# Five refillable places for expert weights in a two-layer hybrid decoder trunk, expert loop written out

**Trace summary.** One profiled execution on the slowest core, in us unless ns is written; L12 is line 12 of the kernel. 1 busy time (PEld: TensorE's weight loads), 2 busy tenths in 40 slices (PEclk: granted clock), 3 DMA queues, 4 the chain that ended last, 5 costly groups with the idle time before them and its releaser, 6 DMA issues.

```text
span 989.9 us, 15097 instructions
## 1 busy us (share of the span) xinstructions
PE 869.2 (88%) x4958; PEld 506.1 (51%) x4958; DVE 294.5 (30%) x833; ACT 266.7 (27%) x702; POOL 75.8 (8%) x80
## 2 busy tenths in 40 slices
PE   4999989898998888886699998989899888888767
PEld 2754875564544444443374577657454443444333
DVE  2037864343111111112204776434411111111102
ACT  3133561212222222222203435321222222222110
POOL 0180000040000000000008000003100000000000
PEclk9999979999999999999799996998999999999899
DMA  8972300537999999997228230025499999999451
GB/s 248 314 220 85 129 1 1 205 136 269 362 422 421 423 421 422 423 374 250 88 85 244 85 127 2 1 112 228 166 349 417 422 423 420 422 422 421 182 215 42
DMA packets 64453, 247.48 MB, mean 250 GB/s; under 512 B 22537, under 2 KB 24809, under 8 KB 39060
## 3 DMA queue, kind: packets, MB, share of 16 engines
q1 hardware_dynamic: 63132, 242.45, 62.6%
q0 software_dynamic: 704, 2.77, 1.0%
q10 hardware_dynamic: 568, 1.65, 0.5%
HBM read 245.79 MB, written 2.63 MB: 251 GB/s over the span
## 4 chain that ended last, share of the span: by engine, by line
PE 62%; DMA 24%; DVE 6%; issue 3%; ACT 2%; SPq 1%; ACTq 0%; DVEq 0%
DMA ring<-in_moe_w_up 23%; PE PS L1091 14%; PE PS L727 11%; PE PS L1101 6%; PE PS L961 4%; PE PS L740 3%; PE PS L1223 3%; PE PS L1081 3%; PE PS L1017 2%; PE PS L1046 2%; PE PS L1107 2%; PE PS L991 1%; PE PS L704 1%; PE PS L714 1%; PE PS L1096 1%
## 5 line engine op out<-in xcount | busy, mean ns | idle before, releaser
L1091 PE MATMUL PS<-ring,arena 128*64 128x256 f32 x2048 | 263.8, 400 | 60.0 <-DMA ring<-in_moe_w_up 49.3
L1091 PEld LDWEIGHTS PS<-ring,arena 128*64 128x64 f32 x2048 | 139.8, 137 | 185.0 <-issue 61.2
L2087 DVE COPY arena<-PS 128x512 f32 x66 | 45.7, 692 | 299.4 <-PE PS L1107 299.4
L1101 PE MATMUL PS<-ring,arena 128*64 128x512 f32 x512 | 120.7, 593 | 1.8 <-ACT arena L1466 1.8
L727 PE MATMUL PS<-ring,arena 128*128 128x512 f32 (+2 forms) x320 | 112.5, 508 | 2.1 <-ACT arena L1243 2.1
L727 PEld LDWEIGHTS PS<-ring,arena 128*128 128x128 f32 x320 | 56.0, 190 | 52.7 <-issue 42.8
L1463 ACT ACTIVATE arena<-PS 128x128 f32<-128x128 f32 x66 | 18.3, 278 | 166.1 <-PE PS L1091 166.1
L1243 ACT ACTIVATE arena<-PS 128x512 f32<-128x512 f32 (+7 forms) x62 | 32.2, 531 | 106.8 <-PE PS L740 35.1
L1101 PEld LDWEIGHTS PS<-ring,arena 128*64 128x64 f32 x512 | 35.0, 135 | 50.7 <-issue 39.9
L1466 ACT ACTIVATE arena<-PS 128x128 f32<-128x128 f32 x66 | 18.3, 277 | 143.7 <-PE PS L1096 143.7
L2084 DVE TENSOR_TENSOR arena<-arena,PS 128x128 f32<-128x128 f32 x66 | 19.0, 287 | 119.1 <-ACT arena L1463 118.6
(11 more groups left out here) (313 smaller groups left out, 881.9 us busy)
## 6 DMA issues: line engine op xcount, KB each, us to landing
ring<-in_moe_w_gate SPq DMA_DIRECT2D x64, 1024.0 KB, 12.4
ring<-in_moe_w_up SPq DMA_DIRECT2D x64, 1024.0 KB, 14.5
ring<-in_moe_w_down SPq DMA_DIRECT2D x64, 1024.0 KB, 10.8
ring<-in_w_in SPq DMA_DIRECT2D x6, 2048.0 KB, 10.4
ring<-in_w_out SPq DMA_DIRECT2D x4, 2048.0 KB, 8.6
ring<-in_w_in SPq DMA_DIRECT2D x2, 2632.0 KB, 9.7
ring<-in_w_in SPq DMA_DIRECT2D x2, 1440.0 KB, 11.3
ring<-in_nsa_cmp_w SPq DMA_DIRECT2D x4, 512.0 KB, 12.5
```

The source lines that it names most:

```text
L1091: ins = pe.matmul(PS[k * WIN:(k + 1) * WIN, u % 3, 0:FE], xw[u % 3][:, m, :], w[:, :, m, k:FE:2], start=(m == 0), stop=(m == KM - 1))
L1101: ins = pe.matmul(PS[k * WIN:(k + 1) * WIN, 4 + u % 3, :], hT[:, f, :], w[:, f, k * 512:(k + 1) * 512], start=(f == 0), stop=(f == 1))
L2087: return dve.tensor_copy(ysT[:, :, bass.ds(o, WIN)].rearrange("p (k j) n -> p k j n", k=2), PS[:, 7, :].rearrange("p (j k n) -> p k j n", ...
```

**Old kernel.**

| | us |
|---|---|
| median of 3 runs | 997.73 (997.03 to 999.11) |
| the profiled execution's own time | 991.72 |
| its span in the profile | 989.9 |
| TensorE busy | 869.2 (88%) |
| VectorE busy | 294.5 (30%) |
| ScalarE busy | 266.7 (27%) |
| chain that ended last | PE 62%, DMA 24%, DVE 6%, issue 3% |
| HBM read | 245.79 MB, 251 GB/s over the span |

**Computes.**

```python
def hier_moe(x, w_group, b_group, w_expert, b_expert, w_gate, w_up, w_down):
    ...
    expert_id = g_idx * EXPERTS_PER_GROUP + e_idx
    combine = (jax.nn.one_hot(expert_id, N_EXPERTS, dtype=f32) * e_w[..., None]).sum(1).astype(dt)
    h = jax.nn.silu(jnp.einsum('nd,edf->nef', xt, w_gate)) * jnp.einsum('nd,edf->nef', xt, w_up)
    y = jnp.einsum('nef,ne,efd->nd', h, combine, w_down)
    return y.reshape(bsz, T, D)

def reference(...):
    for l in range(DEPTH):
        h = rms_norm(x, norm1_g[l])
        proj = h @ w_in[l]
        ...
        y_a = nsa_mixer(a_q, a_kv, a_gate, rel_bias, ...)     # uses the relative bias
        y_b = mlstm_mixer(b_qk, b_v, b_if, b_o, ...)
        y_c = mla_mixer(c_dq, c_dkv, c_kr, positions, ..., mla_w_uq[l], ..., mla_w_ukv[l], ...)
        y = jnp.concatenate([rms_norm(y_a, nsa_out_norm[l]), y_b, rms_norm(y_c, mla_out_norm[l])], axis=-1)
        x = x + y @ w_out[l]
        x = x + hier_moe(rms_norm(x, norm2_g[l]), ...)
    return x
```

**Patch.** The places become five, used in turn (`PLACES`): the three of the ring, "extra", and a new one, "keep", and all five are refilled. Keep's gate and up lie over the relative bias and two projection matrices of attention (`w_uq`, `w_ukv`); its down lies over `xT`, free once the router's product is done. So the bias table is read again from HBM in each layer, by SyncE's queue. The y windows (`yw`), formerly over `xT`, move onto `Cw`, so the transpose of `Cw` moves ahead of expert 1. Experts 1 and 4 have their gate and up requested in the attention stage. The expert loop is written out on all engines, the job counts are loaded after expert 8 rather than behind the loop, and the layer loop carries a hint for its back edge.

```diff
+PLACES = [1, "keep", 2, 0, "extra"]
+N_PLACES = len(PLACES)
+def place_of(e):
+    return PLACES[e % N_PLACES]
+ITEM_SLOT = [0, 1, 2, 0, 1, 2, 0]
+JOB_SLOT = 2
...
-        bias_t = sb("bias_t", [P, AH, BIASW])
+        keep = sb("keep", [P, AH * BIASW + 2 * CHD * QK + CHD * P])
+        bias_t = keep[:, 0:AH * BIASW].rearrange("p (h w) -> p h w", h=AH)
...
+        w_uq = keep[0:QRC, uq_at:ukv_at].rearrange("p (r n) -> p r n", r=2)
+        w_ukv = keep[:, ukv_at:ukv_at + CHD * P]
+        keep_gu = keep[:, 0:2 * KM * FE].rearrange("p (g m f) -> p g m f", g=2, m=KM)
...
-        yw = [carve(D // 2, start=xT_at + i * (D // 2)) for i in range(3)]
+        yw = [carve(D // 2, start=Cw_at + i * (D // 2)) for i in range(3)]
+        keep_dn = carve(2, D, start=xT_at)
...
+        def gu_place(e):
+            p = place_of(e)
+            return {"keep": keep_gu, "extra": extra_gu}[p] if p in ("keep", "extra") else w_gu(p)
+        def gu_has_landed(lay, e):
+            p = place_of(e)
+            if p in ("keep", "extra"):
+                return gu_landing(e), lay * (32 * uses_of(p)) + 32 * (e // N_PLACES + 1)
+            return gu_landing(e), lay * LANDED_PER_LAYER[p] + 16 * ITEM_SLOT.count(p) + 32 * (e // N_PLACES + 1)
...
+        def layers(eng):
+            return nc.Fori(0, DEPTH, engines=OrderedEngineSet([eng.engine]), hint_back_edge=True)
...
 # SyncE
                 moe_load(sp, lay)
+                sp.wait_ge(bias_dma, 32)
+                row = AH * 514
+                skew = bass.AP(tensor=bias_rows.tensor, offset=P - 1, ap=[[row - 1, P], [514, AH], [1, BIASW]])
+                sp.dma_start(bias_t, skew).then_inc(bias_landed, 16)
...
-                for e, use in enumerate(["T1b", "wo10", "wo11"]):
+                sp.wait_ge(*is_filled(lay, "T1b"))
+                load_expert_gate_up(lay, 0)
+                load_expert_down(lay, 0)
+                sp.wait_ge(*is_evacuated(lay, f"LB{N_GROUPS_ATT - 1}"))
+                load_expert_gate_up(lay, 1)
+                sp.wait_ge(yA_ready.sem, yA_ready.at(lay, 1))
+                load_expert_gate_up(lay, 4)
+                for e, use in ((2, "wo10"), (3, "wo11")):
                     sp.wait_ge(*is_filled(lay, use))
-                    load_gate_up(lay * NE + e, w_gu((E0 + e) % NSLOTS), landed[(E0 + e) % NSLOTS])
-                    load_down(lay * NE + e, w_dn((E0 + e) % NSLOTS), down_landed[(E0 + e) % NSLOTS])
-                load_gate_up(lay * NE + EXTRA, extra_gu, extra_landed)
+                    load_expert_gate_up(lay, e)
+                    load_expert_down(lay, e)
+                sp.wait_ge(*is_filled(lay, "rout"))
+                settle(sp)
+                load_expert_down(lay, 1)
                 sp.wait_ge(*is_filled(lay, "xs7"))
                 settle(sp)
-                load_down(lay * NE + EXTRA, extra_dn, extra_down_landed)
-                for e in (4, 5, 6):
-                    load_expert(lay, e, (E0 + e - 1) % NSLOTS, e - 4)
-                with sp.Fori(0, (NEX - 7) // 3) as it:
-                    for u in range(3):
-                        e = it * 3 + (7 + u)
-                        load_expert(lay, e, (E0 + 6 + u) % NSLOTS, e - 3)
+                load_expert_down(lay, 4)
+                for e in range(N_PLACES, NEX):
+                    sp.wait_ge(gu_done.sem, gu_done.at(lay, e - N_PLACES + 1))
+                    load_expert_gate_up(lay, e)
+                    sp.wait_ge(y_full.sem, y_full.at(lay, e - N_PLACES + 1))
+                    load_expert_down(lay, e)
...
-                sp.wait_ge(y_full.sem, y_full.at(lay, NEX - 2))
+                sp.wait_ge(y_full.sem, y_full.at(lay, max(e for e in range(NEX) if place_of(e) == JOB_SLOT) + 1))
...
 # TensorE
                 gate_up(0, gu_weights(0), range(KM)).then_inc(gu_done.sem, 1)
-                step(1, 1)
                 turn_combine()
-                for e in range(2, 7):
-                    step(e, e)
-                with pe.Fori(0, (NEX - 7) // 3) as it:
-                    for u in range(3):
-                        step(it * 3 + (7 + u), 7 + u, it)
+                for e in range(1, NEX):
+                    step(e)
+                    if e == 8:
+                        pe.wait_ge(jobs_made.sem, jobs_made.at(lay, 1))
+                        settle(pe)
+                        n_jobs, before = job_counts(pe)
...
 # ScalarE
-                gate(1, 1)
                 full("cw0")
                 evac(cwT[:, 0:2, :], bank("cw0").rearrange("p (k n) -> p k n", k=2), "cw0")
-                with act.Fori(0, (NEX - 4) // 3) as it:
-                    for u in range(3):
-                        gate(it * 3 + (u + 2), u + 2)
-                for e in range(NEX - 2, NEX):
-                    gate(e, e, ahead=False)
+                for e in range(1, NEX):
+                    gate(e, e, ahead=(e < NEX - 2))
+                    if e == 8:
+                        act.wait_ge(jobs_made.sem, jobs_made.at(lay, 1))
+                        settle(act)
+                        n_jobs, before = job_counts(act)
...
 # VectorE
-                dve.wait_ge(bias_dma, 48)
+                dve.wait_ge(bias_landed, (lay + 1) * 16)
...
-                gated(1, 1)
                 full("cw1")
                 release(dve.tensor_copy(cwT[:, 2:4, :], bank("cw1").rearrange("p (k n) -> p k n", k=2)), "cw1")
-                with dve.Fori(0, (NEX - 4) // 3) as it:
-                    for u in range(3):
-                        stored(it * 3 + u)
-                        gated(it * 3 + (u + 2), u + 2)
...
+                gated(1, 1)
+                for e in range(NEX):
+                    stored(e)
+                    if e + 2 < NEX:
+                        gated(e + 2, e + 2)
+                    if e == 8:
+                        settle(dve)
+                        n_jobs, before = job_counts(dve)
```

More of the change, by code:

```diff
@@ L23 @@
 import concourse.bass as bass
+from concourse.bass import OrderedEngineSet
 from concourse import mybir
@@ L73, with uses_of @@
 NSLOTS = 3
[L74 to L79, removed]
+PLACES = [1, "keep", 2, 0, "extra"]
+N_PLACES = len(PLACES)
+def place_of(e):
+    return PLACES[e % N_PLACES]
+def uses_of(place):
+    return len([e for e in range(NEX) if place_of(e) == place])
+ITEM_SLOT = [0, 1, 2, 0, 1, 2, 0]
+JOB_SLOT = 2
 JOB = NEX % 3
@@ L148, in landed_at @@
 def landed_at(item):
[L150 to L155, removed]
+    s = ITEM_SLOT[item]
+    return s, 16 * ITEM_SLOT[:item + 1].count(s)
+DOWN_PER_LAYER = [16 * uses_of(s) for s in range(NSLOTS)]
+LANDED_PER_LAYER = [16 * ITEM_SLOT.count(s) + 32 * uses_of(s) for s in range(NSLOTS)]
 def trunk(nc, t, out):
@@ L191, in trunk @@
         ones = sb("ones", [P, P])
-        bias_t = sb("bias_t", [P, AH, BIASW])
+        keep = sb("keep", [P, AH * BIASW + 2 * CHD * QK + CHD * P])
+        bias_t = keep[:, 0:AH * BIASW].rearrange("p (h w) -> p h w", h=AH)
+        uq_at, ukv_at = AH * BIASW, AH * BIASW + 2 * CHD * QK
         sel4 = sb("sel4", [4, 4 * P])
@@ L196, in trunk @@
         rot = sb("rot", [P, 2, 4, CH, 16])
-        w_uq = sb("w_uq", [QRC, 2, CHD * QK])
-        w_ukv = sb("w_ukv", [P, CHD * P])
+        w_uq = keep[0:QRC, uq_at:ukv_at].rearrange("p (r n) -> p r n", r=2)
+        w_ukv = keep[:, ukv_at:ukv_at + CHD * P]
+        keep_gu = keep[:, 0:2 * KM * FE].rearrange("p (g m f) -> p g m f", g=2, m=KM)
         w_cmp2 = sb("w_cmp2", [P, HD])
@@ L299, in trunk @@
         tmpS = carve(CH, NSLOT)
+        Cw_at = at[0]
         Cw = carve(CH, NSLOT)
@@ L351, in trunk @@
         extra_down_landed = ctx.enter_context(nc.semaphore("extra_down_landed"))
+        keep_landed = ctx.enter_context(nc.semaphore("keep_landed"))
+        keep_down_landed = ctx.enter_context(nc.semaphore("keep_down_landed"))
+        bias_landed = ctx.enter_context(nc.semaphore("bias_landed"))
         n_att_dmas, n_moe_dmas = 20, 5
@@ L457, in bank, with has_landed, dn_place, gu_landing @@
             return PS[:, USE[use][0], :]
-        def has_landed(lay, item, extra=0):
+        def has_landed(lay, item):
             s, v = landed_at(item)
-            return landed[s], lay * LANDED_PER_LAYER[s] + v + extra
+            return landed[s], lay * LANDED_PER_LAYER[s] + v
+        def gu_place(e):
+            p = place_of(e)
+            return {"keep": keep_gu, "extra": extra_gu}[p] if p in ("keep", "extra") else w_gu(p)
+        def dn_place(e):
+            p = place_of(e)
+            return {"keep": keep_dn, "extra": extra_dn}[p] if p in ("keep", "extra") else w_dn(p)
+        def gu_landing(e):
+            p = place_of(e)
+            return {"keep": keep_landed, "extra": extra_landed}[p] if p in ("keep", "extra") else landed[p]
+        def dn_landing(e):
+            p = place_of(e)
+            return {"keep": keep_down_landed, "extra": extra_down_landed}[p] if p in ("keep", "extra") else down_landed[p]
+        def gu_has_landed(lay, e):
+            p = place_of(e)
+            if p in ("keep", "extra"):
```

(95 more changed lines are left out.)

1 line of the change is left out of this document (removed).

**Forecast.** The prediction took DMA transfers to bound the expert loop. Its terms, 14.9 (transfers) + 2.4 (counts) + 1.0 (mark) - 1.5 (code fetch and bias), gave 16.8 us saved, so 981 us, range 974 to 990.

**After the run.** The changed kernel takes 963.98 us (median; 958.47 to 968.46) where the kernel before took 997.38 us in the same comparison (984.94 to 999.11). The profiled execution of the changed kernel took 968.46 us, with a span of 966.6 us, against 989.9 us before. Medians are over all executions, while ratios and mean clocks leave out those more than 1.5% above the fastest of their kernel.

What follows compares the result with a forecast made beforehand.

Steps and rivals of the forecast that it cites:

- the job counts: End of the expert loop: value loads on ScalarE and a TensorE wait save 1.2 us a layer, 2.4 in all.
- the mark: Turn of the layer: the hint may take 1 us, once, off a wait of 2.80 us.
- one transfer fewer: Expert loop: 26 loads inside instead of 27, so the last weights land 7.46 us sooner a layer, 14.9 in all.
- the fifth load: Ahead of the expert loop: the added load falls where DMA is nearly idle, 1 GB/s at 150-175 us, 100 at 200-225.
- TensorE's own steps: Expert loop: 6.2 us apart with weights resident, 186 us for thirty, under some 212 us, so they don't bind.
- the first refill starts at the same event: Expert loop: the first refill still starts when expert 0's gate and up are done; no size given.
- the written-out loop: Expert loop: fetching its code through full DMA engines, with the bias read again each layer, costs 1.5 us.
- strongest risk: Written-out expert loop: fetching starves TensorE, ScalarE or SyncE, some 2 us a step, about 1060 us; slower 0.08.

**Why the prediction was wrong in size.**

The kernel got faster by 33 us, from 997.38 to 963.98 us, where 16.8 us were forecast, with 981 us and a range of 974 to 990. The largest single cause is the forecast one, less transfer time in a loop that the DMA engines bound; it was sized right, at 15 us. What failed is what the prediction put beside it: it left out a late request of the old loop, took too little for the mark, and had no term for TensorE's granted clock, which slowed the job's products behind the wait for the counts and was higher on the whole in the changed kernel.

**Right: the loop is bound by transfers, and one transfer fewer in it saves its full length.** The prediction took 7.46 us for one expert's 3 MB and put the fifth load into stages where the DMA engines had room. With four refillable places instead of five, and all else as in the changed kernel, the time from the first refill to the last landing was 205.9 us a layer (mean of two) against 198.4: 7.5 us; the kernel took 976.2 us against 961.4, at mean granted clocks of 0.971 and 0.970. TensorE's own steps, 6.2 us apart, did not bind. The Trainium skill, DMA: Bandwidth & Descriptors, section "Where 436 GB/s comes from", puts the ceiling of the ports at 435 GB/s; the 421 GB/s of the saturated stages lie close under it, so more places could hardly have raised the rate; they move bytes out of the loop.

**Missed: the refill that the old ring left out.** The prediction said that the first refill starts at the same event and that the last weights land one transfer sooner, and no more. But the fourth place, which held expert 3, was filled once a layer. So when expert 3's product was done nothing could be asked for, and expert 7 had to wait for expert 4's product: its request came at 256 us instead of about 252, and between 260 and 265 us the DMA engines had 234 GB/s where a kernel with four places all refilled has 424. That kernel needs 205.9 us for the same 27 refills that took 208.3 before: up to 2.4 us a layer, 4.8 in all. With the gap put back into the changed kernel, where five experts are ahead, it cost 1.0 us a layer; how much of the 2.4 it makes in the kernel before stays open. The loop as a whole gave 9.9 us a layer, 7.5 + 2.4.

**Mis-sized: the job counts, by the clock behind the wait.** The prediction took 1.2 us a layer, for two value loads on ScalarE and a wait of 1.43 us on TensorE. The wait from the start of the last down product to the job's first product went from 6.1 and 6.0 us to 4.5: 1.5 to 1.6 us a layer, so the wait itself was nearly sized right. But the stretch from the last down product to the job's down product went from 13.1 and 13.8 us to 9.9 and 9.9: 3.2 and 3.9 us. The rest of it is TensorE's clock, which is either the full 2.4 GHz or the low 1.2 GHz. Before, the granted clock was 0.87 over this stretch in layer 0 and the job's 32 gate and up products took 5.46 us, 6.35 in layer 1; in the changed kernel it was 1.00 and they took 3.86 in both. The engine had stood idle for most of the wait ahead of them. In all eight such stretches with the long wait, over four kernels, the products took 5.46 to 6.66 us; in ten with the short one they took 3.86 or 3.87 eight times, and 5.37 (in a second trace of the changed kernel) and 5.46 the other two. So the shorter wait mostly spares the low clock there, but not always. Nor does it all stay gained: the two later jobs of layer 1 took 6.42 and 6.25 us in the changed kernel, 3.90 and 5.47 before. The Trainium skill, TensorE: Matmul & The Clock Gate, section "What's actually happening", says that the clock follows how busy TensorE has lately been; the slower products behind the longer wait agree with that.

**Mis-sized: the mark on the layer loop.** 1 us was taken, and the turn of the layer went from 5.7 to 3.5 us, as the wait of 2.80 us on VectorE's sequencer fell to 0.54 (0.51 with the mark as the only change). The Trainium skill, Runtime: NRT & Kernel Launch, section "Instruction fetch mechanics", says that a taken branch to a target not yet fetched has to wait for it; a wait of this kind, cut by a hint that changes nothing else, agrees with that.

**Not foreseen: the granted clock moved with the edits.** At one clock the change is worth about 26 us of its 33; the rest goes with a mean clock of 0.970 (eight executions) against 0.963 (32 executions). Over those 32 executions of the kernel before, the span falls by 0.7 us for each 0.001 of clock. The mark alone made the kernel before 4.3 us faster, with a clock of 0.967 against 0.962; the early counts alone 9.7 us, with 0.972 against 0.962; undoing both in the changed kernel made it 20 us slower (961.4 to 981.7 us), with 0.956 against 0.970. Their own stretches amount to 2.2, 5.5 and 8.4 us. Taken to one clock with those 0.7 us, the three are worth under 1, some 2 and some 7 us (estimates, good to 1 or 2 us). So the runs show that the mean clock differs between these kernels, and that over half of each of the three differences goes with it. They do not show why. The shorter wait ahead of the job explains the clock of the job's products and no more, and part of the difference lies where the edits cannot act by a shorter wait: in layer 0 the first gather product, ahead of the expert loop, began at 206.8 us with the early counts alone, at 210.0 in the kernel before, at 210.9 with the mark alone and at 216.0 with the loop alone written out (mean clocks of these traces 0.977, 0.967, 0.962 and 0.944), though the instructions up to it are the same.

**Too small a cost on its own: the written-out loop.** The prediction allowed 1.5 us, bias included, and named as its strongest risk that fetching starves an engine. With nothing but the loop written out, the kernel before took 1005.9 us against 994.6, a ratio of 1.010 (1.006 to 1.015). TensorE's waits in the loop stayed those for weights, 23.6 us against 21.9 in layer 0. In each layer the time to the last landing was some 1.0 us longer and the one from there to the last down product 1.5 us longer, with products at the low clock. The mean granted clock was 0.953; taken to one clock, some 4 of the 10 us are left (an estimate). The Trainium skill, Runtime: NRT & Kernel Launch, section "Instruction fetch mechanics", also says that kernels prefer full unrolling because branches break the fetch; here the measurement decides otherwise, for this loop. Whether the changed kernel, whose loop is written out too, bears the same cost was not measured. Why the clock is lower with straight-line code stays open.

The bias that is read again in each layer shows no cost: in layer 1 the stretch from the turn's end to the gather took 195.6 us in the changed kernel and 198.2 before, at granted clocks of 0.94 and 0.92. A cost of a us or so could hide in that difference.

The traced sum, then: 2 x 7.5 for the transfer, 2 x 2.4 for the refills, 2.2 for the turn and 7.1 for the job stretches are about 29 us. The pair of traces showed 23.3, as the first gather of layer 0 began 3.6 us later, at a lower clock, and the stretch behind layer 1's first job was 3.5 us longer. Executions at one clock say 26.

**What to carry to other kernels.**

In a loop that transfers bound, count the bytes that are still to be moved once it starts and then read the request times one by one: a place that is not refilled shows as a late request and a dip in GB/s, even while the compute engine is busy. Where the granted clock of a stage is below 1, a longer wait of TensorE can cost twice what it grew by, as the one ahead of the job did: 1.6 us of wait and 1.6 us of slower products. Compare executions at the same mean granted clock before a difference of a few us is explained. Writing a loop out is worth a run of its own: on the kernel before it alone cost 1%.

**What was unexpected of the hardware.**

- The span of one and the same kernel, the one before, varied over the executions compared between 983.6 and 997.1 us, and its mean granted clock between 0.974 and 0.957: 0.7 us for each 0.001.
- Small edits that leave TensorE's products as they are went with a different mean: 0.953 with the expert loop written out, 0.963 before, 0.972 with the job counts loaded early.
- The job's 32 gate and up products took from 3.86 to 6.66 us, for the same work, by the clock granted behind the wait ahead of them.
